# Query projection of a Gated DeltaNet head: high and low halves of the activations in one moving operand

**Trace summary.** How to read it: one execution, slowest core, us unless ns; L and a number is a source line. 1 busy time by engine, 2 the same in 40 slices (tenths; PEclk the granted TensorE clock), 3 DMA queues, 4 the chain that set the end, 5 groups by cost and what they waited for, 6 DMA issues and landing times.

```text
span 592.3 us, 8680 instructions; the slowest of 8 cores (581.7 to 592.3 us)
## 1 busy us (share of the span) xinstructions
PE 536.7 (91%) x3266; PEld 414.7 (70%) x3266; DVE 401.1 (68%) x685; ACT 325.1 (55%) x532; POOL 265.6 (45%) x221
## 2 busy tenths in 40 slices
PE   3669999999899979998999988899999999899994
PEld 1235778787688868775777766778888788785763
DVE  1897479777868999686999978554446544564432
ACT  3633456645555572575777748152555454556652
POOL 0765333432524257898888852621101101112662
PEclk9769999999999999999999989799999999989999
DMA  8602336534452612403121110104112122202530
GB/s 205 204 0 72 107 110 183 146 87 145 147 175 89 196 45 59 145 11 115 52 61 51 32 44 0 46 7 123 47 42 53 45 79 79 81 1 72 177 107 36
DMA packets 38601, 51.49 MB, mean 87 GB/s; under 512 B 25568, under 2 KB 27040, under 8 KB 38560
## 3 DMA queue, kind: packets, MB, share of 16 engines
q1 hardware_dynamic: 38560, 50.94, 28.7%
HBM read 47.22 MB, written 3.70 MB: 86 GB/s over the span
## 4 chain that ended last, share of the span: by engine, by line
PE 56%; DVE 16%; POOL 9%; ACT 7%; DMA 6%; issue 5%; SPq 1%; DVEq 0%; ACTq 0%; POOLq 0%
PE pp L1562 15%; PE pp L1584 11%; POOL w_lo L625 5%; PE pair L1600 4%; PE pp L1710 3%; PE pair L1664 3%; DMA w_raw<-in_w_q 3%; DVE work L1110 3%; PE pair L1913 3%; PE pair L1931 3%; ACT w_hi L731 2%; PE pair L1791 2%; PE pair L1938 2%; DMA keys<-in_wab 2%; PE pp L1745 1%
## 5 line engine op out<-in xcount | busy, mean ns | idle before, releaser
L625 POOL TENSOR_TENSOR w_lo<-w_raw,w_hi 128x1024 fp32r<-128x1024 f32 x28 | 68.0, 2428 | 171.3 <-ACT w_hi L731 171.3
L1562 PE MATMUL pp<-hT_hi,w_hi 128*128 128x512 f32 x256 | 106.0, 414 | 7.0 <-DVE hT_lo L1118 3.1
L1562 PE MATMUL pp<-hT_hi,w_lo 128*128 128x512 f32 x256 | 101.2, 395 | 0.0
L1562 PE MATMUL pp<-hT_lo,w_hi 128*128 128x512 f32 x256 | 100.8, 394 | 0.0
L1562 PEld LDWEIGHTS pp<-hT_hi,w_hi 128*128 128x128 f32 x256 | 48.4, 189 | 27.3 <-issue 7.7
L1331 DVE SCALAR_TENSOR_TENSOR work<-work,eglast,pair 128x128 f32<-128x128 f32 x48 | 16.4, 345 | 73.6 <-PE pair L1938 73.6
L1584 PE MATMUL pp<-hT_hi,w_hi 128*128 128x512 f32 x128 | 56.2, 439 | 3.3 <-DVE work L1174 2.1
L1562 PEld LDWEIGHTS pp<-hT_lo,w_hi 128*128 128x128 f32 x256 | 48.7, 190 | 10.8 <-issue 1.7
L1562 PEld LDWEIGHTS pp<-hT_hi,w_lo 128*128 128x128 f32 x256 | 48.7, 190 | 10.2
L1584 PE MATMUL pp<-hT_hi,w_lo 128*128 128x512 f32 x128 | 55.6, 435 | 0.0
L1584 PE MATMUL pp<-hT_lo,w_hi 128*128 128x512 f32 x128 | 53.8, 421 | 0.0
(11 more groups left out here) (255 smaller groups left out, 1312.0 us busy)
## 6 DMA issues: line engine op xcount, KB each, us to landing
grams<-in_xT SPq DMA_DIRECT2D x8, 512.0 KB, 11.7
w_raw<-in_w_k SPq DMA_DIRECT2D x8, 512.0 KB, 4.9
w_raw<-in_w_z SPq DMA_DIRECT2D x8, 512.0 KB, 4.7
work<-in_w_z SPq DMA_DIRECT2D x8, 512.0 KB, 3.6
work<-gc_rows SPq DMA_DIRECT2D x8, 512.0 KB, 5.9
w_raw<-in_w_x SPq DMA_DIRECT2D x8, 512.0 KB, 3.8
w_raw<-in_w_v SPq DMA_DIRECT2D x8, 512.0 KB, 3.6
w_raw<-in_w_o SPq DMA_DIRECT2D x8, 512.0 KB, 3.5
```

Of the source, the lines that this page charges most:

```text
L625: nc.gpsimd.tensor_tensor(w_lo[buf][:], w_raw[RAWS[unit][0]][:], w_hi[buf][:].bitcast(F32), ALU.subtract).then_inc(lo_split[buf], 1)
L1562: mm = nc.tensor.matmul(dst[:, cols], w[buf][:, d * P:(d + 1) * P], h[:, d, cols], start=(r == 0), stop=(r == PASSES * KT - 1))
```

**Timings so far.**

- time, median of 3 runs: 592.6 us (591.13 to 597.03)
- profiled execution, slowest core: span 592.3 us
- the eight cores: 581.7 to 592.3 us
- TensorE busy: 536.7 us (91%), 3266 matmuls
- VectorE busy: 401.1 us (68%)
- ScalarE busy: 325.1 us (55%)
- GpSimd busy: 265.6 us (45%)
- chain that ended last, TensorE's share: 56%

**Reference program.**

```python
h = rmsnorm(x, norm_w)                                  # (1, 1024, 1024)
proj = jnp.einsum('bsd,de->bse', h, w_in)
lru_x, lru_z, dn_qkv, dn_z, dn_b, dn_a = jnp.split(proj, SPLITS, axis=-1)
...
qkv = jax.nn.silu(causal_dwconv(dn_qkv, dn_conv_w)).astype(f32)   # width 4
q, k, v = jnp.split(qkv, [DN_KEY_DIM, 2 * DN_KEY_DIM], axis=-1)
q = l2norm(q.reshape(B_, S_, DN_HEADS, DN_HEAD_K)) * (DN_HEAD_K ** -0.5)
...
y = jnp.concatenate([y_lru, y_dn], axis=-1)
return x + jnp.einsum('bse,ed->bsd', y, w_out)          # then a final rmsnorm
```

**Change tried.** The two halves of the activations become one tile, so that one access pattern reads 132 columns of the high half and 132 of the low half (the 128 tokens and four ahead of them). The high weights and then the low weights multiply these 264 columns, and add into 264 columns of PSUM: the first 132 hold weights by high activations, the last 132 weights by low ones, the product of the two low halves now included. ScalarE copies the last 132 to SBUF, VectorE adds them to the first 132 in PSUM, and then the taps read the sum. On ScalarE the rounding of the next gate block now stands between that copy and the first tap.

```diff
-        hT_hi = sb("hT_hi", [P, KT, S], F32R)
-        hT_lo = sb("hT_lo", [P, KT, S], F32R)
+        hT = sb("hT", [P, 2, KT, S], F32R)
+        hT_hi, hT_lo = (hT[:, i, :, :] for i in range(2))
...
+        q_low = sb("q_low", [P, QCOLS])
...
-        q_ps = pair3[:, HALF:HALF + 2 * P]
+        q_ps = pair3[:, HALF:HALF + 2 * QCOLS]
...
+                def query_low(h):
+
+                    act.wait_ge(projected[1], q_unit(h)[1] + 1)
+                    if h > 0:
+                        act.wait_ge(q_summed, h)
+                    nc.scalar.activation(q_low[:], q_ps[:, QCOLS:2 * QCOLS], ACT.Copy).then_inc(q_copied, 1)
+
                 def query_tap(h):
-                    act.wait_ge(projected[1], q_unit(h)[1] + 1)
-                    nc.scalar.activation(queries[:, h, :], q_ps[:, P:2 * P], ACT.Copy,
+                    act.wait_ge(q_summed, h + 1)
+                    nc.scalar.activation(queries[:, h, :], q_ps[:, HALO:QCOLS], ACT.Copy,
...
+                    query_low(h)
+                    high(z_unit(2 * h + 1))
                     query_tap(h)
-                    high(z_unit(2 * h + 1))
...
+                def query_sum(h):
+
+                    dve.wait_ge(q_copied, h + 1)
+                    nc.vector.tensor_tensor(q_ps[:, 0:QCOLS], q_ps[:, 0:QCOLS], q_low[:], ALU.add) \
+                        .then_inc(q_summed, 1)
...
-                        nc.vector.scalar_tensor_tensor(out=queries[:, h, :], in0=q_ps[:, P - i:2 * P - i],
+                        nc.vector.scalar_tensor_tensor(out=queries[:, h, :], in0=q_ps[:, HALO - i:QCOLS - i],
...
+                    query_sum(h)
                     query_taps(h)
...
-                        for n, (w, hh) in enumerate(((w_hi, hT_hi), (w_hi, hT_lo), (w_lo, hT_hi))):
-                            mm = nc.tensor.matmul(q_ps, w[buf][:, d * P:(d + 1) * P], hh[:, d, OWN - P:S],
-                                                  start=(d == 0 and n == 0), stop=(d == KT - 1 and n == PASSES - 1))
+                        for n, w in enumerate((w_hi, w_lo)):
+                            mm = nc.tensor.matmul(q_ps.rearrange("p (j s) -> p j s", j=2), w[buf][:, d * P:(d + 1) * P],
+                                                  hT[:, :, d, OWN - HALO:S],
+                                                  start=(d == 0 and n == 0), stop=(d == KT - 1 and n == 1))
```

More of the change, by code:

```diff
@@ L49 @@
 OWN = S - P
+HALO = 4
+QCOLS = P + HALO
 GATES = NH * NC
@@ L383, in build @@
         v_half, v_first, v_tapped, edge_kept = (sem(n) for n in "v_half v_first v_tapped edge_kept".split())
-        tap_first, tapped, q_first, q_tapped = (sem(n) for n in "tap_first tapped q_first q_tapped".split())
+        tap_first, tapped, q_copied, q_summed, q_first, q_tapped = (
+            sem(n) for n in "tap_first tapped q_copied q_summed q_first q_tapped".split())
         q_ready, v_ready = sem("q_ready"), sem("v_ready")
```

**Outcome.** Slower: a run takes 0.84% more time than it did.

| | before | after |
|---|---|---|
| time, median of 5 runs each | 592.81 us (591.13 to 597.03) | 600.19 us (595.57 to 600.97) |
| ratio after to before, 95% interval | | 1.0084 [1.0045, 1.0123] |
| profiled execution, slowest core | span 592.3 us | span 594.0 us |
| TensorE busy, matmuls | 536.7 us, 3266 | 537.4 us, 3202 |
| VectorE busy | 401.1 us | 410.3 us |

A forecast was written before the change was run, and what follows sets the result against it. A loop through TensorE, 20.9 us per query, was taken to bound the key stage. Head 0 gives 0.6 us, head 1 takes 1.1, heads 2 to 6 give 5.0, less 1: 3.5 us, so 589.1 us, range 586.0 to 594.5.

The forecast's parts named there:

- The shorter query: Key stage, TensorE's loop: 16 query matmuls of 264 columns replace 24, saving 1.0 us a head, 0.6 in head 0.
- The feared slow rate of two stretches of 132 columns: Query matmuls: moving operand in two stretches runs at a lower rate; part of slower by over 1%, chance 0.14.
- Head 1: Only four key matmuls stand before the scores, so later taps start the scores about 1.1 us later.
- Heads 6 and 7: Later taps push VectorE's inverse steps and key taps into GpSimd's split: head 7 gives about nothing, head 6 loses some.
- late loads: Loads that don't land earlier, taken off together with head 6's collision: another 1 us in all.
- The stages behind inherit the difference: Stages after the keys keep the whole 3.5 us won there, giving 589.1 us.
- The way to the other side that the prediction named: Heads 2 to 7: late VectorE delays scores, 1.8 us a head, 598 us; slower by over 1% had chance 0.14.

The follow-up runs named there:

- the two last experiments: Changed kernel's short query without copy, add and late tap, GpSimd's split held in heads 6 and 7: ratio 0.9883; kernel before with that hold: ratio 1.0004.

**Why the prediction was wrong.**

The forecast was 589.1 us, 0.6% faster; measured were 600.19 us and a ratio of 1.0084, outside the range of 586.0 to 594.5 us. The main cause is that short VectorE steps run into GpSimd's operations in the last two heads of the stage, which eats the gain: with GpSimd's split held back until these steps are done, the ratio is 0.9973 [0.9939, 1.0007]. On top of it, and most of what makes the slowest core slower than before, lies a lower clock on two cores, whose cause is open.

**The shorter query: right.** The prediction took 1.0 us a head from the chain, 0.6 us in head 0; head 0 gave 1.0 us (18.2 to 17.2). The 24 matmuls of 3.14 us became 16 of 264 columns in 2.21 us, 0.93 us less, and the heads in the middle of the stage went from 19.7 to 18.7 us each. The feared slow rate of two stretches of 132 columns did not come: 0.138 us a matmul beside 0.131 for 256 columns, where 0.134 had been reckoned.

**Head 1: the mechanism right, the size not.** The prediction had 1.1 us for later taps. TensorE's wait for the taps grew by 2.0 us (from 1.14 to 3.14), of which 0.9 is the query that ended sooner; but then its clock stood at 1.2 GHz, and the 16 score matmuls behind took 3.41 in place of 2.05 us. The head took 2.7 us more. That the clock is a term of its own is seen in a kernel with the short query but without the copy, the add and the late tap: every core waited 2.1 us for the taps in head 1, and core 0, whose clock stayed up, took 17.7 us for the head, core 1, whose clock fell, 19.3.

**Heads 6 and 7: the step that failed, and the main cause.** The prediction said that the later taps push VectorE's small inverse steps into GpSimd's split, and put that at "about nothing" net in head 7, where it could then cost no more than the 1.0 us that the query gives, and with late loads at 1 us in head 6. Head 6 took 2.9 us more than before and head 7 4.3 us more. As the shorter query takes 1.0 us off each, the collision and what follows from it cost 3.9 and 5.3 us. An inverse step of 0.3 us that starts while GpSimd is in an operation takes until that ends, 1.8 to 2.5 us; the steps hang on each other, so the next one is caught by GpSimd's next operation. Before, seven of the eight steps in head 7 were through or under way when GpSimd began its split, and one was caught; after, three are. In head 6 none was caught before, and two are after. VectorE then comes late to what the last scores wait for, and TensorE's pause before them grew from 3.0 to 8.3 us; in head 6 TensorE waits 2.3 us for a weight split of VectorE's behind the caught steps, and on five cores its clock fell then. Held back until the steps are done, with nothing else changed in the changed kernel, GpSimd's split catches none: head 7 takes 19.4 us in place of 25.4, and the ratio to the kernel before goes from 1.0084 [1.0045, 1.0123] to 0.9973 [0.9939, 1.0007]. The same hold in the kernel before, where one step is caught, takes 1.6 us from head 7 and leaves the whole where it was (1.0004 [0.9959, 1.0050]). In head 6 the hold shows less, 21.4 us in place of 22.6, as it makes TensorE wait some 3 us for the held split there; that the caught steps are head 6's cost rests on the wait behind them.

The Trainium skill says of this, in "SBUF — State Buffer", "Who interferes with whom", that a VectorE instruction with two SBUF inputs contends with a GpSimd instruction that reads SBUF, that the port pair they share is an exclusive lock, and that a VectorE instruction with at most one SBUF input, outside the modes that use two ports, does not contend. The traces agree on both sides: 2.43 us in place of 0.34 for a step of two SBUF inputs, and 3.91 us for the three key taps, which read PSUM and one SBUF tile, whether the split runs beside them or not. So the key taps, which the prediction counted among what runs into the split, pay nothing there.

**What moves the steps and the split together.** The prediction saw only the taps moving back. The query is also what GpSimd's split is timed from: 0.93 us off it starts the split 7.1 us after the query's start in place of 8.1, while VectorE's steps still begin 5.8 us after it (6.2 us on three cores). With the short query and without copy, add or late tap, head 7 still took 25.1 us; with the old query and only the first tap moved behind the rounding, it took 26.4. Either half is enough, as the kernel before had room for neither: its eighth step starts 2.5 us after the first, and the split came 2.3 us after the first. With both halves it comes 1.2 us after it (1.0 on three cores), with the short query alone 1.7, with the late tap alone 1.3, and three steps are caught in each. In head 6 it takes the late taps: the short query alone left it at 19.0 us, the late tap alone took 21.6.

**The stages behind inherit the difference: only in part.** In the medians the last scores start 4.4 us later. On cores 0 to 5, whose clock had no such stretch in the middle stage, the spans of the profiled executions are 2.3 us above those before on average (588.6 against 586.3). Over more executions it is 1.7 us: 589.5 over all five of the changed kernel, 587.8 over 16 of the kernel before in a later session. With the split held back the same cores average 585.1 us over eight executions, 4.4 us less than without the hold and 2.7 us less than before, of the 3.5 us that the last scores start sooner; the ratio of 0.9973 has 1 inside its interval, so that this gain is not clear of the noise in the time of the slowest core.

**What the prediction left out: two cores with a lower clock.** In all five executions of the changed kernel cores 6 and 7 have a mean clock of 0.935 to 0.952, and in all five one of them is the slowest, in four at 597.9 to 599.4 us; the other six are mostly at 585 to 594 us. In the middle stage, by windows of 225 to 345 us, core 7 and then core 0 of the changed kernel, and then core 7 of the kernel before:

```profile
225.00:345.00 120.00, 119.97 (x444) 88.85 (x444) 102.26 (x110) 70.35 (x82) 96.35 (x94) 0.89 0.22 65
```

```profile
225.00:345.00 120.00, 116.81 (x526) 86.73 (x526) 108.22 (x114) 76.44 (x92) 102.56 (x95) 0.99 0.22 64
```

```profile
225.00:345.00 120.00, 116.03 (x524) 85.36 (x522) 104.27 (x109) 77.23 (x93) 105.18 (x95) 0.99 0.20 59
```

So the waits in the stage of the keys go with about 2 us on the undisturbed cores, in place of the 3.5 us that were to be won, and most of the 7.4 us between the two medians lies in this clock: the slowest of cores 0 to 5 is at 592.0 us in the changed kernel and at 591.9 in the kernel before (medians of the five and the 16 executions).

Why it comes is open. It goes with the long pause in one session: the three kernels with 8 us before the last scores (the short query alone, the first tap alone moved behind the rounding, and the changed kernel with that tap moved ahead again) had cores under a mean clock of 0.93 in 22 of 24 executions, the changed kernel with the split held in 2 of 10, and the kernel before in 1 of 17. But in the session of the two last experiments, on another chip, kernels without the long pause had such cores too: the kernel before in 6 of 14 executions, with times up to 635 us, and the two with the split held in 2 of 5 and 3 of 11. And in the changed kernel the first such stretch comes long before the pause, at about 100 us; core 7 and then core 4, windows of 98 to 116 us:

```profile
98.00:116.00 18.00, 18.00 (x89) 15.55 (x88) 13.95 (x29) 10.42 (x13) 7.75 (x6) 0.84 0.41 125
```

```profile
98.00:116.00 18.00, 17.81 (x96) 14.78 (x95) 15.36 (x29) 11.12 (x14) 7.77 (x6) 1.00 0.41 124
```

So the pause isn't needed for it. The Trainium skill, in "TensorE: Matmul & The Clock Gate", "Seeing it yourself", has a peak-current limiter that takes a whole die to 13/16 of the clock once three of its cores run dense matmuls. The level agrees (stretches at 0.81). That it takes the whole die does not agree in the traces kept here, as cores 4 and 5 stayed at 0.99 to 1.00 in most of these stretches while 6 and 7 were low; in the longest executions, as the one of 633.10 us with the split held, all four cores of a die were at a mean clock of 0.811 to 0.848.

**The way to the other side that the prediction named** was a wait of 1.8 us in each of heads 2 to 7, of scores for late taps, 598 us. The time was near, the mechanism not: in heads 2 to 5 the scores waited for nothing.

**What to carry to other kernels.**

A matmul saving on the critical path also shifts every engine that is timed from it; before counting on it, lay the other engines' timelines over each other by the new offset, and look for a VectorE operation of two SBUF inputs that now starts inside a GpSimd one. A chain of short dependent steps is the worst to put there: each step is caught anew, for the whole of a GpSimd operation. Where such a chain ends a wait of TensorE, hold the GpSimd operation back until the chain is through (here 1.9 us of holding took 6.0 us from head 7, and 1.3 us of it took 1.2 us from head 6), and count a pause of TensorE at its length and the slower matmuls behind it.

**What the runs showed of the hardware that was not expected.**

- One line order changed on ScalarE, the first tap behind a rounding of 1.05 us, with the same work on all engines, cost 8 to 10 us on the cores whose clock stayed up (592.9 to 600.0 us against 581.7 to 592.3 in the profiled executions, and 595.7 against 587.8 us on average over all).
- A pause of TensorE of the same 2.1 us left its clock at full on one core and let it fall to 1.2 GHz on another of the same run: windows of 84 to 92 us in the kernel with the short query but without copy, add and late tap, cores 0 and 1.

```profile
84.00:92.00 8.00, 6.37 (x38) 5.68 (x39) 6.04 (x8) 5.63 (x8) 4.48 (x2) 1.00 0.45 160
```

```profile
84.00:92.00 8.00, 7.56 (x36) 6.93 (x37) 4.90 (x6) 4.00 (x6) 4.46 (x2) 0.79 0.38 151
```

- Two cores of a die can stand at a granted clock of 0.81 for long while the other two of it are at full: core 6 did so from 240 to 392 us where only the first tap was moved behind the rounding.
